# The head of a one-core encoder kernel: weight vector ahead of the root, the root by a diagonal in the transposing products

## The chip, the cores and the metric

The kernel runs on one core of a Trainium2 chip. The metric is the device time of one launch in microseconds, as the median of the timed runs.

## The reference

One layer of an encoder trunk on 512 tokens of width 1024, all float32. The change touches only its first step and the start of the second:

```python
def rms_norm(x, g):
    xf = x.astype(jnp.float32)
    y = xf * lax.rsqrt(jnp.mean(xf * xf, axis=-1, keepdims=True) + EPS)
    return (y * g.astype(jnp.float32)).astype(x.dtype)

h = rms_norm(x, g_mix)
proj = h @ w_in      # conv input, q, k, v, indexer q / k / head weights, two gates
...                  # conv branch; top-128 sparse attention chosen by the indexer; merge; w_out
x = x + mixer
h = rms_norm(x, g_ffn)
x = x + hier_moe(h)  # 32 experts, one group of 8 per token, 2 experts in it
return rms_norm(x, g_final)
```

## The kernel before

The 512 tokens are four blocks of 128 rows. ScalarE squares each block as it lands, GpSimd takes the root, VectorE multiplies the block by root and weight vector, and TensorE transposes it by the identity into PSUM. ScalarE and VectorE then split the transposed block into a rounded high part and the rest, `h_hi` and `h_lo`. Each projection is a unit of 8 steps in k with three products each (high by high, high by low, low by high). The weight of a unit is split in the same way: the high part on ScalarE (`split_hi`), the rest on GpSimd (`split_lo`). Unit 0 (40 columns: indexer key and head weights) waits for its weight's rest and for all eight pieces of `h_lo`; the indexer's top-k on VectorE, the attention and the experts follow from the units.

Of the kernel before, what the change touches and what calls it, by code (L numbers as in the profile page):

```python
# [23 lines left out]
ALU = mybir.AluOpType  # L24
ACT = mybir.ActivationFunctionType
AX = mybir.AxisListType.X

P = 128
# [31 lines left out]
def spread(ap, axis, n):  # L60

    shape = list(ap.shape)
    shape.insert(axis, n)
    return ap.unsqueeze(axis).to_broadcast(shape)


def build(nc, x, g_mix, w_in, conv_w, conv_b, conv_ln_g, conv_ln_b, w_conv_out, w_attn_out, w_out,
          rel_bias, g_ffn, w_gr, b_gr, w_er, b_er, w_e_gate, w_e_up, w_e_down, g_final, out):
    _, T, D = x.shape
    TB = T // P  # L70
    KD = D // P
# [20 lines left out]
    NSMALL = ID + IH  # L92
# [7 lines left out]
    with ExitStack() as ctx:  # L100
# [6 lines left out]
        bank = [ctx.enter_context(nc.psum_tensor(f"bank{i}", [P, BANK], F32)) for i in range(8)]  # L107
# [18 lines left out]
        hrow = r1[:, 0:4096].rearrange("p (b n) -> p b n", b=TB)  # L126
# [3 lines left out]
        xr = sb("x_rows", [P, TB, D])  # L130
# [11 lines left out]
        h_hi = part("h_hi", [P, KD, T], r0_at + 4 * 8192)  # L142
        h_lo = part("h_lo", [P, KD, T], r1_at + 4 * 4096)
# [6 lines left out]
        gflat = gates[:, :, :].rearrange("p k n -> p (k n)")  # L150
# [18 lines left out]
        glu = glu_room[:, 0:CC * (PAD + T)].rearrange("p (c n) -> p c n", c=CC)  # L169
        bm = sb("bm", [P, 4, T])  # L170
        score, work = bm[:, 2, :], bm[:, 3, :]
        ring = bm
        xg = vrow[:, :, :].rearrange("p b n -> p (b n)")
        kTf = kT[:, :, :].rearrange("p g n -> p (g n)")
# [7 lines left out]
        ident = sb("ident", [P, P])  # L182
        ones = sb("ones", [P, P])
        ones_b = sb("ones_b", [P, P], BF16)
# [12 lines left out]
        gmix = gflat[:, 4096:5120]  # L197
# [4 lines left out]
        ss = sb("ss", [P, 3, TB])  # L202
        rs = sb("rs", [P, 3, TB])
# [14 lines left out]
        def piece(words):  # L218
# [51 lines left out]
        ld_x = [sem(f"ld_x{b}") for b in range(TB)]  # L270
        ld_rows = sem("ld_rows")
        ld_gmix = sem("ld_gmix")
# [17 lines left out]
        st_out = sem("st_out")  # L290
        zeroed = sem("zeroed")

        names = """consts_ready ss_done var_ready rstd_ready h_ready cv_mm cv_ev xt_mm hhi_ready hlo_ready
            g_ready w_hi w_lo unit_mm unit_ev index_lo glu_done conv_step vt_mm vt_ev ix_mm ix_relu ix_acc
            mask_ready conv_ready ln_mm yc_ready sq_ready lnvar_ready lnstd_ready diag_ready z_ready silu_ready s_hi s_lo
            qk_mm lg_done nm_ready ex_done ri_ready p_ready pt_mm pt_ev pv_mm ot_ev o_hi o_lo gate_ready branch_ev
# [4 lines left out]
        S = {n: sem(n) for n in names}  # L301
# [31 lines left out]
        def unit_part(u, part_):  # L333

            raw = unit_raw(u)
            k, n = raw.shape[1], raw.shape[2]
            if u >= WO1:

                q, r = divmod(u - WO1, 2)
                return (o_part, s_part)[q][:, r, 2 * part_:2 * part_ + 2, :]  # L340
            return w_part[:, u % 2, part_, 0:k * n].rearrange("p (k n) -> p k n", k=k)
# [200 lines left out]
        def _(pool):  # L542
            g = nc.gpsimd
# [21 lines left out]

            for b in range(TB):

                pool.wait_ge(S["var_ready"], b + 1)
                g.tensor_tensor(rs[:, 0, b:b + 1], ss[:, 0, b:b + 1], mhalf[:], ALU.pow)\
                    .then_inc(S["rstd_ready"], 1)  # L570
# [59 lines left out]
            for n, r in enumerate(place_rank):  # L630
                last = g.memset(place_of[:, n:n + 1], float(r))
# [77 lines left out]
        def _(pe):  # L709
            mm = nc.tensor.matmul  # L710
            tr = nc.tensor.transpose
            pe.wait_ge(S["consts_ready"], 1)
            def transpose_rows(rows, ready, mm_sem, ev_sem, banks, after=None):

                for b in range(TB):
                    pe.wait_ge(ready, b + 1)
                    view = rows[:, b, :].rearrange("p (q k) -> p k q", k=KD)
                    for kh in range(2):
                        n = 2 * b + kh
                        if n >= len(banks):  # L720
                            pe.wait_ge(ev_sem, n - len(banks) + 1)
                        for kk in range(4):
                            last = tr(bank[banks[n % len(banks)]][:, kk * P:(kk + 1) * P], view[:, 4 * kh + kk, :],
                                      ident[:])
                        last.then_inc(mm_sem, 1)
                    if after and b:
                        after(b - 1)
                if after:
                    after(TB - 1)

            transpose_rows(hrow, S["h_ready"], S["xt_mm"], S["hlo_ready"], (4, 5, 6, 7))
            pe.wait_ge(S["hlo_ready"], 2 * TB)

            def products(out_, a_parts, b_parts, start, stop):

# [20 lines left out]
            def project(u):  # L756

                k_steps(u, range(KD))

            def index_products(group):  # L760

                b, hb = 1 + group // 2, group % 2
                n = P * (b + 1)
                for i in range(4):
                    turn = 4 * group + i
                    if turn >= 4:
                        pe.wait_ge(S["ix_relu"], turn - 3)
                    rows = slice(32 * i, 32 * i + 32)
                    products(bank[2 + i][:, 0:n], [qi_part[rows, p, hb, b * P:(b + 1) * P] for p in range(2)],
                             [ki_part[rows, p, 0:n] for p in range(2)], True, True).then_inc(S["ix_mm"], 1)  # L770

            for u in range(4):
                project(u)

            for b in range(TB):
                last = tr(bank[7][:, b * IH:(b + 1) * IH], wiT[:, b * P:(b + 1) * P], ident[0:IH, 0:IH])
# [9 lines left out]
            for c in range(CC):  # L786
                last = tr(bank[7][:, c * (TAPS + 3):(c + 1) * (TAPS + 3)], cvrow[:, c * P:(c + 1) * P],
                          ident[0:TAPS + 3, 0:TAPS + 3])
            last.then_inc(S["cv_mm"], 1)
            pe.wait_ge(S["unit_ev"], 5)  # L790
            for b in range(TB):
                last = tr(bank[6][:, b * P:(b + 1) * P], vT[:, b * P:(b + 1) * P], ident[:])
# [137 lines left out]
            for u in range(WO0, WO1):  # L930
                pe.wait_ge(S["w_lo"], u + 1)
                pe.wait_ge(S["m_lo"], 2 * (u - WO0) + 2)
                for b in range(TB):
                    for kk in range(2):
                        last = merged_products(0, b, u, kk)
# [68 lines left out]
            for b in range(TB):  # L1004
                last = mm(bank[3][:, 0:NE], ones_b[:], Mb[:, b, :], start=(b == 0), stop=(b == TB - 1))
# [4 lines left out]
            for b in range(TB):  # L1010
                for c in range(4):
                    half, e = divmod(c, 2)
# [80 lines left out]
            for b in range(TB):  # L1093
                last = tr(bank[5][:, b * P:(b + 1) * P], col_w[:, b, :], ident[:])
# [31 lines left out]
        def _(act):  # L1126
# [3 lines left out]
            def split_hi(u):  # L1130

                if u == 0:
                    act.wait_ge(ld_small, 16)
                elif u < AO0:
                    p = (u - 1) // 2
                    act.wait_ge(ld_win[p % 2], 16 * (p // 2) + 16)
                elif u < CO0:
                    act.wait_ge(ld_wao, 16)
                elif u < WO0:
                    act.wait_ge(ld_wco, 16)  # L1140
                else:
                    act.wait_ge(ld_wout[(u - WO0) // 4], 16)
                if u >= WO1:
                    act.wait_ge(S["unit_mm"], CO0 if u < WO1 + 2 else WO0)
                elif u >= 2:
                    act.wait_ge(S["unit_mm"], u - 1)
                a(unit_part(u, 0), unit_raw(u), ACT.Copy).then_inc(S["w_hi"], 1)  # L1147
# [40 lines left out]
                    a(relu[:, turn % 8, 0:n], bank[2 + i][:, 0:n], ACT.Relu).then_inc(S["ix_relu"], 1)  # L1188


            for b in range(TB):
                act.wait_ge(ld_x[b], 16)
                a(gflat[:, b * D:(b + 1) * D], xr[:, b, :], ACT.Square, accum_out=ss[:, 0, b:b + 1])\
                    .then_inc(S["ss_done"], 1)

            for n in range(2 * TB):
                if n == 4:
                    split_hi(0)
                    split_hi(1)
                act.wait_ge(S["xt_mm"], n + 1)  # L1200
                b, kh = n // 2, n % 2
                a(h_hi[:, 4 * kh:4 * kh + 4, b * P:(b + 1) * P],
                  bank[4 + n % 4][:].rearrange("p (k n) -> p k n", k=4), ACT.Copy).then_inc(S["hhi_ready"], 1)
            act.wait_ge(S["ss_done"], TB)
            for u in range(4):
                step(u)
# [241 lines left out]
        def _(dve):  # L1448
# [9 lines left out]
            def mean_square(which, b):  # L1458

                dve.wait_ge(S["ss_done"], TB * which + b + 1)  # L1460
                v.tensor_scalar(ss[:, which, b:b + 1], ss[:, which, b:b + 1], 1.0 / D, EPS, ALU.mult, ALU.add)\
                    .then_inc(S["var_ready"], 1)


            dve.wait_ge(ld_gmix, 16)

            def h_low(n):

                dve.wait_ge(S["hhi_ready"], n + 1)
                b, kh = n // 2, n % 2  # L1470
                at_ = (slice(None), slice(4 * kh, 4 * kh + 4), slice(b * P, (b + 1) * P))
                v.tensor_tensor(h_lo[at_], bank[4 + n % 4][:].rearrange("p (k n) -> p k n", k=4),  # L1472
                                h_hi[at_].bitcast(F32), ALU.subtract).then_inc(S["hlo_ready"], 1)

            mean_square(0, 0)
            for b in range(TB):
                if b + 1 < TB:
                    mean_square(0, b + 1)
                dve.wait_ge(S["rstd_ready"], b + 1)
                v.scalar_tensor_tensor(hrow[:, b, :], xr[:, b, :], rs[:, 0, b:b + 1], gmix, ALU.mult, ALU.mult)\  # L1480
                    .then_inc(S["h_ready"], 1)
                if b >= 2:
                    h_low(2 * b - 4)
                    h_low(2 * b - 3)
            for n in range(2 * TB - 4, 2 * TB):
                h_low(n)

            dve.wait_ge(ld_relb, 16)
# [455 lines left out]
```

## Time and profile before

| | |
|---|---|
| median of 3 runs | 647.61 us (645.27 to 648.2) |
| profiled execution: its time, its span | 645.91 us, 644.1 us |
| TensorE busy | 570.9 us (89% of the span) |
| VectorE, ScalarE, GpSimd busy | 346.7, 223.5, 292.7 us |
| chain that ended last, by engine | PE 65%, DVE 18%, DMA 8%, ACT 4% |
| granted TensorE clock, whole span | 0.97 |

In the profile PE is TensorE's products and PEld its weight loads, DVE is VectorE, ACT is ScalarE, POOL is GpSimd. L723 is line 723 of the kernel. The chain of waits is followed back from the last instruction, at each step to what released it. The timeline lists instructions by their start.

### The profile page before, as it was taken

What the parts mean: (1) busy time and instruction counts of PE and PEld (TensorE: products, weight loads), DVE (VectorE), ACT (ScalarE), POOL (GpSimd) and SP (SyncE); (2) the same over time, 40 slices, a digit from 0 to 9 for tenths busy, and PEclk for the clock granted to TensorE, in tenths of its full rate; (3) what the DMA queues carried; (4) which work ended last, traced back from release to release, by engine and by line L of the source; (5) the groups of instructions that cost most, each with busy time, mean ns of one, the idle gap of its engine ahead of it and who ended that gap; (6) DMA issues with size and microseconds to landing.
All of it is one profiled execution on the core that took longest, in us unless ns stands there. A gap on an engine that the chain in (4) does not pass through costs nothing.

```text
span 644.1 us, 12498 instructions
## 1 busy us (share of the span) xinstructions
PE 570.9 (89%) x4408; PEld 377.4 (59%) x4411; DVE 346.7 (54%) x852; ACT 223.5 (35%) x420; POOL 292.7 (45%) x468
## 2 busy tenths in 40 slices
PE   2899999999999998999999986887698888988981
PEld 2677788877666675877788833443344444444430
DVE  4518999999979897359613386111121122112156
ACT  6445333244755674464334121111011111111222
POOL 5344344459997431344570004544244444454431
PEclk9999999999999999899999789899899999999996
DMA  9132732622222006820849889999999999999963
GB/s 299 36 106 67 224 103 66 141 66 67 66 66 66 1 1 203 320 104 28 325 154 385 287 312 389 376 411 404 409 408 383 407 409 407 407 408 406 400 271 131
DMA packets 66549, 153.24 MB, mean 238 GB/s; under 512 B 14066, under 2 KB 30450, under 8 KB 66510
## 3 DMA queue, kind: packets, MB, share of 16 engines
q1 hardware_dynamic: 61246, 144.09, 60.8%
q0 software_dynamic: 5120, 8.13, 3.4%
q10 hardware_dynamic: 144, 0.52, 0.3%
q8 instruction: 22, 0.36, 0.2%
q14 instruction: 17, 0.14, 0.1%
HBM read 145.11 MB, written 16.27 MB: 251 GB/s over the span
## 4 chain that ended last, share of the span: by engine, by line
PE 65%; DVE 18%; DMA 8%; ACT 4%; issue 3%; POOL 1%; SPq 0%; DVEq 0%; POOLq 0%; ACTq 0%
PE bank L738 28%; PE bank L1058 15%; PE bank L1078 8%; DVE bm L1523 5%; DVE m L1522 4%; DMA region<-in_w_e_down 3%; DVE conv_buf L1514 3%; PE bank L816 2%; PE bank L1022 2%; PE bank L849 2%; DMA region<-expert_rows 1%; PE bank L965 1%; PE bank L837 1%; PE bank L1068 1%; DVE mask_b L1806 1%
## 5 line engine op out<-in xcount | busy, mean ns | idle before, releaser
L595 POOL TENSOR_TENSOR w_part<-region,w_part 128x1024 fp32r<-128x1024 f32 (+1 forms) x52 | 109.7, 2110 | 145.2 <-ACT w_part L1147 145.2
L738 PE MATMUL bank<-h_hi,w_part 128*128 128x512 f32 (+1 forms) x528 | 173.0, 397 | 1.7 <-DVE h_lo L1472 1.7
L738 PEld LDWEIGHTS bank<-h_hi,w_part 128*128 128x128 f32 (+1 forms) x528 | 98.0, 186 | 28.4 <-issue 4.9
L738 PE MATMUL bank<-h_lo,w_part 128*128 128x512 f32 (+1 forms) x264 | 103.1, 390 | 0.0
L1058 PE MATMUL bank<-region,kT 128*32 128x256 f32 x1408 | 86.6, 401 | 10.7 <-DMA region<-in_w_e_up 6.0
L1806 DVE TENSOR_TENSOR mask_b<-mask_b,bank 128x128 f32<-128x128 f32 x30 | 8.6, 288 | 151.4 <-ACT mask_b L1404 151.4
L1147 ACT ACTIVATE w_part<-region 128x1024 fp32r<-128x1024 f32 (+1 forms) x52 | 48.0, 925 | 104.5 <-PE bank L738 104.4
L645 POOL TENSOR_TENSOR carrier<-mhalf 128x1 f32<-128x1 f32 x183 | 33.9, 203 | 104.4 <-ACT qT L1409 87.3
L1058 PEld LDWEIGHTS bank<-region,kT 128*32 128x32 f32 x1408 | 49.0, 115 | 53.2 <-issue 23.7
L1557 DVE SCALAR_TENSOR_TENSOR bank<-glu,cv,bank 128x256 f32<-128x256 f32 x196 | 78.6, 479 | 0.0
L738 PEld LDWEIGHTS bank<-h_lo,w_part 128*128 128x128 f32 (+1 forms) x264 | 49.1, 186 | 9.6
L1078 PE MATMUL bank<-region,mask_b 128*32 128x512 f32 x352 | 42.3, 598 | 1.8 <-DVE mask_b L1810 1.4
L1404 ACT ACTIVATE mask_b<-bank 128x128 f32<-128x128 f32 x30 | 8.3, 278 | 100.6 <-PE bank L1058 100.6
L660 POOL DMA_INDIRECT bm<-h_rows,gi x34 | 36.2, 1065 | 5.0 <-issue 0.4
L699 POOL DMA_INDIRECT expert_rows<-qT,si x30 | 31.0, 1033 | 13.9 <-issue 13.7
L1409 ACT ACTIVATE qT<-bank 128x512 f32 (+1 forms) x28 | 16.7, 598 | 56.1 <-PE bank L1078 56.1
L1058 PE MATMUL bank<-gates,kT 128*32 128x256 f32 x512 | 29.2, 380 | 0.9 <-issue 0.7
L1068 PE MATMUL bank<-ident,mask_b 128*128 128x128 f32 x30 | 9.8, 328 | 20.9 <-DVE mask_b L1806 20.9
L603 POOL TENSOR_SCALAR bm<-glu,cv 128x512 f32<-128x512 f32 x17 | 26.6, 1566 | 0.9
L1058 PEld LDWEIGHTS bank<-gates,kT 128*32 128x32 f32 x512 | 17.3, 110 | 15.6 <-issue 7.1
L1522 DVE MAX8 m<-bm 128x8 f32<-128x256 f32 (+2 forms) x45 | 25.3, 561 | 1.5
L738 PE MATMUL bank<-o_part,w_part 128*128 128x512 f32 x96 | 25.1, 420 | 0.7 <-POOL w_part L595 0.7
(287 smaller groups left out, 876.7 us busy)
## 6 DMA issues: line engine op xcount, KB each, us to landing
region<-in_w_e_gate SPq DMA_DIRECT2D x44, 512.0 KB, 14.3
region<-in_w_e_up SPq DMA_DIRECT2D x44, 512.0 KB, 14.9
region<-in_w_e_down SPq DMA_DIRECT2D x22, 1024.0 KB, 18.6
region<-in_w_in SPq DMA_DIRECT2D x16, 1024.0 KB, 6.1
gates<-in_w_e_gate SPq DMA_DIRECT2D x20, 512.0 KB
gates<-in_w_e_up SPq DMA_DIRECT2D x20, 512.0 KB
conv_buf<-in_w_e_down SPq DMA_DIRECT2D x8, 1024.0 KB
expert_rows<-glu SPq DMA_DIRECT2D x1, 4096.0 KB, 19.6
```

Source lines behind the costliest of these rows:

```text
L595: g.tensor_tensor(unit_part(u, 1), unit_raw(u), unit_part(u, 0).bitcast(F32), ALU.subtract)\
L603: link(g.tensor_scalar(bm[:, 1, :], glu[:, c, j:j + T], cv[:, c, j:j + 1], None, ALU.mult))
L645: ins = g.tensor_tensor(carrier[:, n:n + 1], mhalf[:], mhalf[:], ALU.add)
L660: g.indirect_dma_start(out=ring[:, u, :], out_offset=None, in_=h2_halves, in_offset=bass.IndirectOffsetOnAxis(ap=gi1[:, u:u + 1], axis=0), ...
L699: g.indirect_dma_start(out=y_halves, out_offset=bass.IndirectOffsetOnAxis(ap=si1[:, q:q + 1], axis=0), in_=ys[:, q, :], in_offset=None, bo ...
L738: last = mm(out_, a_parts[p], b_parts[q], start=start and x_ == 0, stop=stop and x_ == 2)
L1058: last = mm(bank[0][32 * c:32 * c + 32, 0:FF], xTs[:, k, at_:at_ + 32], w_gu[slot][:, e, :, half, k, j * P:(j + 1) * P], start=(half == 0 ...
L1078: last = mm(bank[2][32 * c:32 * c + 32, :], hidT[:, at_:at_ + 32], w_dn[slot][:, e, j, n * BANK:(n + 1) * BANK], start=(j == 0), stop=(j = ...
L1147: a(unit_part(u, 0), unit_raw(u), ACT.Copy).then_inc(S["w_hi"], 1)
L1522: link(v.max(m8[:], src[:, 0:n]))
L1523: link(v.match_replace(work[:, 0:n], m8[:], src[:, 0:n], NEG))
L1557: ins = v.scalar_tensor_tensor(out_, shifted, cv[:, c, j:j + 1], so_far, ALU.mult, ALU.add)
```

## The change

VectorE multiplies blocks 0 to 2 by the weight vector alone, as the rows land; GpSimd does block 3. VectorE puts each block's root on a diagonal (`rdiag`), and TensorE's products by that diagonal transpose and scale the block in one go. The pieces go through six banks where they went through four. ScalarE squares block 3 after the first two evictions, and does `split_hi(1)` after all of them. Unit 0 runs in two halves of 256 tokens: the first waits for four pieces of `h_lo`, the second for all eight. At the start TensorE does 16 products of ones, whose result is not used.

```diff
--- before.py
+++ after.py
@@ -169,6 +169,7 @@
         glu = glu_room[:, 0:CC * (PAD + T)].rearrange("p (c n) -> p c n", c=CC)
         bm = sb("bm", [P, 4, T])
         score, work = bm[:, 2, :], bm[:, 3, :]
+        rdiag = bm[:, 1, :].rearrange("p (b n) -> p b n", b=TB)
         ring = bm
         xg = vrow[:, :, :].rearrange("p b n -> p (b n)")
         kTf = kT[:, :, :].rearrange("p g n -> p (g n)")
...
@@ -565,6 +566,10 @@
 
             for b in range(TB):
 
+                if b == TB - 1:
+                    pool.wait_ge(ld_gmix, 16)
+                    pool.wait_ge(ld_x[b], 16)
+                    g.tensor_tensor(hrow[:, b, :], xr[:, b, :], gmix, ALU.mult).then_inc(S["h_pool"], 1)
                 pool.wait_ge(S["var_ready"], b + 1)
                 g.tensor_tensor(rs[:, 0, b:b + 1], ss[:, 0, b:b + 1], mhalf[:], ALU.pow)\
                     .then_inc(S["rstd_ready"], 1)
@@ -710,26 +715,24 @@
             mm = nc.tensor.matmul
             tr = nc.tensor.transpose
             pe.wait_ge(S["consts_ready"], 1)
-            def transpose_rows(rows, ready, mm_sem, ev_sem, banks, after=None):
-
-                for b in range(TB):
-                    pe.wait_ge(ready, b + 1)
-                    view = rows[:, b, :].rearrange("p (q k) -> p k q", k=KD)
-                    for kh in range(2):
-                        n = 2 * b + kh
-                        if n >= len(banks):
-                            pe.wait_ge(ev_sem, n - len(banks) + 1)
-                        for kk in range(4):
-                            last = tr(bank[banks[n % len(banks)]][:, kk * P:(kk + 1) * P], view[:, 4 * kh + kk, :],
-                                      ident[:])
-                        last.then_inc(mm_sem, 1)
-                    if after and b:
-                        after(b - 1)
-                if after:
-                    after(TB - 1)
-
-            transpose_rows(hrow, S["h_ready"], S["xt_mm"], S["hlo_ready"], (4, 5, 6, 7))
-            pe.wait_ge(S["hlo_ready"], 2 * TB)
+            for _ in range(16):
+                mm(bank[0][:].rearrange("p (r n) -> p r n", r=4), ones_b[:], spread(ones_b[:], 1, 4),
+                   start=True, stop=True)
+            for b in range(TB):
+                if b < TB - 1:
+                    pe.wait_ge(S["h_ready"], b + 1)
+                else:
+                    pe.wait_ge(S["h_pool"], 1)
+                pe.wait_ge(S["rdiag_ready"], b + 1)
+                view = hrow[:, b, :].rearrange("p (q k) -> p k q", k=KD)
+                for kh in range(2):
+                    n = 2 * b + kh
+                    if n >= 6:
+                        pe.wait_ge(S["hlo_ready"], n - 5)
+                    for kk in range(4):
+                        last = mm(bank[2 + n % 6][:, kk * P:(kk + 1) * P], view[:, 4 * kh + kk, :], rdiag[:, b, :],
+                                  start=True, stop=True)
+                    last.then_inc(S["xt_mm"], 1)
 
             def products(out_, a_parts, b_parts, start, stop):
 
@@ -757,6 +760,18 @@
 
                 k_steps(u, range(KD))
 
+            def project_halves():
+
+                w = [unit_part(0, p) for p in range(2)]
+                pe.wait_ge(S["w_lo"], 1)
+                for half in range(2):
+                    pe.wait_ge(S["hlo_ready"], TB * (half + 1))
+                    cols = slice(half * 2 * P, (half + 1) * 2 * P)
+                    for k in range(KD):
+                        last = products(bank[0][0:NSMALL, cols], [w[0][:, k, :], w[1][:, k, :]],
+                                        [h_hi[:, k, cols], h_lo[:, k, cols]], k == 0, k == KD - 1)
+                last.then_inc(S["unit_mm"], 1)
+
             def index_products(group):
 
                 b, hb = 1 + group // 2, group % 2
@@ -769,7 +784,8 @@
                     products(bank[2 + i][:, 0:n], [qi_part[rows, p, hb, b * P:(b + 1) * P] for p in range(2)],
                              [ki_part[rows, p, 0:n] for p in range(2)], True, True).then_inc(S["ix_mm"], 1)
 
-            for u in range(4):
+            project_halves()
+            for u in range(1, 4):
                 project(u)
 
             for b in range(TB):
@@ -1188,19 +1204,25 @@
                     a(relu[:, turn % 8, 0:n], bank[2 + i][:, 0:n], ACT.Relu).then_inc(S["ix_relu"], 1)
 
 
-            for b in range(TB):
+            def x_square(b):
+
                 act.wait_ge(ld_x[b], 16)
-                a(gflat[:, b * D:(b + 1) * D], xr[:, b, :], ACT.Square, accum_out=ss[:, 0, b:b + 1])\
+                a(gflat[:, b % 3 * D:(b % 3 + 1) * D], xr[:, b, :], ACT.Square, accum_out=ss[:, 0, b:b + 1])\
                     .then_inc(S["ss_done"], 1)
 
+            for b in range(TB - 1):
+                x_square(b)
             for n in range(2 * TB):
+                if n == 2:
+                    act.wait_ge(S["ss_done"], 1)
+                    x_square(TB - 1)
                 if n == 4:
                     split_hi(0)
-                    split_hi(1)
                 act.wait_ge(S["xt_mm"], n + 1)
                 b, kh = n // 2, n % 2
                 a(h_hi[:, 4 * kh:4 * kh + 4, b * P:(b + 1) * P],
-                  bank[4 + n % 4][:].rearrange("p (k n) -> p k n", k=4), ACT.Copy).then_inc(S["hhi_ready"], 1)
+                  bank[2 + n % 6][:].rearrange("p (k n) -> p k n", k=4), ACT.Copy).then_inc(S["hhi_ready"], 1)
+            split_hi(1)
             act.wait_ge(S["ss_done"], TB)
             for u in range(4):
                 step(u)
@@ -1464,25 +1486,39 @@
 
             dve.wait_ge(ld_gmix, 16)
 
+            def scaled(b):
+
+                dve.wait_ge(ld_x[b], 16)
+                v.tensor_tensor(hrow[:, b, :], xr[:, b, :], gmix, ALU.mult).then_inc(S["h_ready"], 1)
+
+            def rstd_diag(b):
+
+                dve.wait_ge(S["rstd_ready"], b + 1)
+                v.tensor_scalar(rdiag[:, b, :], ident[:], rs[:, 0, b:b + 1], None, ALU.mult)\
+                    .then_inc(S["rdiag_ready"], 1)
+
             def h_low(n):
 
                 dve.wait_ge(S["hhi_ready"], n + 1)
                 b, kh = n // 2, n % 2
                 at_ = (slice(None), slice(4 * kh, 4 * kh + 4), slice(b * P, (b + 1) * P))
-                v.tensor_tensor(h_lo[at_], bank[4 + n % 4][:].rearrange("p (k n) -> p k n", k=4),
+                v.tensor_tensor(h_lo[at_], bank[2 + n % 6][:].rearrange("p (k n) -> p k n", k=4),
                                 h_hi[at_].bitcast(F32), ALU.subtract).then_inc(S["hlo_ready"], 1)
 
-            mean_square(0, 0)
-            for b in range(TB):
-                if b + 1 < TB:
-                    mean_square(0, b + 1)
-                dve.wait_ge(S["rstd_ready"], b + 1)
-                v.scalar_tensor_tensor(hrow[:, b, :], xr[:, b, :], rs[:, 0, b:b + 1], gmix, ALU.mult, ALU.mult)\
-                    .then_inc(S["h_ready"], 1)
-                if b >= 2:
-                    h_low(2 * b - 4)
-                    h_low(2 * b - 3)
-            for n in range(2 * TB - 4, 2 * TB):
+            dve.wait_ge(S["consts_ready"], 1)
+            for b in range(3):
+                scaled(b)
+                mean_square(0, b)
+                if b:
+                    rstd_diag(b - 1)
+            h_low(0)
+            h_low(1)
+            rstd_diag(2)
+            mean_square(0, 3)
+            h_low(2)
+            h_low(3)
+            rstd_diag(3)
+            for n in range(4, 2 * TB):
                 h_low(n)
 
             dve.wait_ge(ld_relb, 16)
```

## Rows read from the trace of the kernel before

**Rows 1.** Timeline of the first 20 us: start, us, engine, line, operation [idle before].

```profile
10.34 4.82 PE L723 MATMUL bank<-ident,region 128*128 128x128 f32 x24 [10.34 <-DVE region L1480]
13.56 0.29 POOL L571 TENSOR_SCALAR_AFFINE_SELECT before<-ones_b 128x128 bf16<-128x128 bf16 x1
...
15.49 3.68 DVE L1472 TENSOR_TENSOR h_lo<-bank,h_hi 128x512 fp32r<-128x512 f32 x6
...
16.21 0.87 POOL L595 TENSOR_TENSOR w_part<-gates,w_part 128x320 fp32r<-128x320 f32 x1
...
17.04 2.36 POOL L595 TENSOR_TENSOR w_part<-region,w_part 128x1024 fp32r<-128x1024 f32 x1
...
19.22 0.43 PE L738 MATMUL bank<-h_hi,w_part 128*40 128x512 f32 x1 [1.68 <-DVE h_lo L1472]
```

**Rows 2.** Chain of waits, first 90 us: start, us, what.

```profile
18.48 0.70 DVE h_lo L1472
...
19.22 22.08 PE bank L738 x96
```

More of the change, by code:

```diff
@@ L291, in build @@
         zeroed = sem("zeroed")
-        names = """consts_ready ss_done var_ready rstd_ready h_ready cv_mm cv_ev xt_mm hhi_ready hlo_ready
+        names = """consts_ready h_pool rdiag_ready ss_done var_ready rstd_ready h_ready cv_mm cv_ev xt_mm hhi_ready hlo_ready
             g_ready w_hi w_lo unit_mm unit_ev index_lo glu_done conv_step vt_mm vt_ev ix_mm ix_relu ix_acc
```

## The prediction

> Up to the first projection the kernel is bound by a relay: square, root, scale, transpose, split. It ends with the last piece of h_lo at 19.18 us, and unit 0 starts at 19.22 us; from there TensorE runs without a gap for 22.08 us [rows 2]. What the head saves should therefore reach the end nearly whole, and all that can be won is what unit 0 starts earlier.
>
> The change takes the root out of VectorE's scaling, so the first transposing products no longer wait until 10.34 us [rows 1]; I estimate 9.6 us. But ScalarE is still busy with squares, and the evictions are what follows. Squaring block 3 in between and split_hi(0) stay ahead of the last evictions, so I estimate the last piece of h_lo at 18.6 us instead of 19.18 us.
>
> GpSimd becomes as late. Before, its constants begin at 13.56 us and the rest of unit 0's weight at 16.21 us, 2.65 us later, taking 0.87 us [rows 1]. Now it also multiplies a block of 128x1024, for which the 2.36 us of the like-sized operation stands [rows 1], and its last root waits behind that. From about 12 us: 2.4 us product, 0.6 us root, 2.65 us constants, 0.87 us rest, so the weight is ready at about 18.5 us. Unit 0 starts near 18.6 us, 0.6 us earlier. Its halves make twice as many products of half the length; their extra loads and starts give back some 0.3 us. The first half can't gain from its early h_lo, since its weight comes no sooner than the second half's data.
>
> The sum is 0.3 to 0.6 us of 647.61 us, under 0.1%: no change that can be told from the spread of the runs. The strongest way to the other side is that GpSimd's product, beside a busy VectorE, takes twice the 2.36 us and its root and constants stretch likewise, so that unit 0 starts 3 us later than before, for 650.9 us [rows 1]. The way to a clear gain is that GpSimd does not hold the first half's weight and unit 0 starts near 15.5 us, for 643.9 us.
>
> Predicted: 647.2 us, range 644.8 to 649.0 us; faster by over 0.5% 0.11, within 0.5% 0.85, slower by over 0.5% 0.04.

## The result

The changed kernel takes 652.58 us (median of 8 runs, 651.18 to 653.99) against 647.65 us before (8 runs, 645.27 to 648.93): a ratio of 1.0078, 95% interval 1.0058 to 1.0099, so 3.8 to 6.4 us slower. The profiled execution has a span of 650.5 us (before 644.1 us).

The timeline of the changed kernel's head (start, us, engine, line, operation [idle before]), beside [rows 1]:

```profile
10.05 15.47 PE L733 MATMUL bank<-bm,region 128*128 128x128 f32 x64
...
11.70 2.36 POOL L572 TENSOR_TENSOR region<-x_rows,gates 128x1024 f32<-128x1024 f32 x1
...
16.54 0.29 POOL L576 TENSOR_SCALAR_AFFINE_SELECT before<-ones_b 128x128 bf16<-128x128 bf16 x1
...
19.20 0.86 POOL L600 TENSOR_TENSOR w_part<-gates,w_part 128x320 fp32r<-128x320 f32 x1
...
25.28 0.36 PE L741 MATMUL bank<-h_hi,w_part 128*40 128x256 f32 x1
...
26.20 0.69 DVE L1505 TENSOR_TENSOR h_lo<-bank,h_hi 128x512 fp32r<-128x512 f32 x1 [1.21 <-ACT h_hi L1223]
27.19 2.42 POOL L600 TENSOR_TENSOR w_part<-region,w_part 128x1024 fp32r<-128x1024 f32 x1 [7.13 <-ACT w_part L1163]
```

TensorE now works without a gap from 10.05 to 25.53 us on the transposing products. The transposes of before took 4.82 us for the first 24 and 1.22 us for the last 8, 6.04 us in all, with pauses between; the last 8 in the kernel before:

```profile
16.32 1.22 PE L723 MATMUL bank<-ident,region 128*128 128x128 f32 x8 [1.16 <-DVE h_lo L1472]
```

Unit 0 starts at 25.28 us, 6.06 us later than at 19.22 us.

The chain of waits of the changed kernel (start, us, what), beside [rows 2]:

```profile
3.91 6.10 PE bank L719 x16
10.01 0.04 issue
10.05 15.47 PE bank L733 x64
25.53 21.95 PE bank L741 x120
47.48 0.34 PE bank L792 x4
...
55.96 1.92 DVE conv_buf L1550
```

From unit 0's first product at 25.28 us to the end of its chain at 47.48 us are 22.20 us, against 22.08 us before. So the halves of unit 0 cost about 0.1 us, and nearly the whole delay lies ahead of them. It stays: VectorE's first sum of the indexer's scores starts at 55.96 us, 6.17 us later than in the kernel before:

```profile
49.79 1.90 DVE conv_buf L1514
```

The transposing instructions by line (duration in ns as minimum/median/maximum, then first and last start), first of the kernel before, then of the changed one:

```profile
L723 PEld LDWEIGHTS bank<-ident,region x32: 185/208/226, 10.3 to 17.2; 128*128 128x128 f32 x32
L723 PE MATMUL bank<-ident,region x32: 272/417/449, 10.3 to 17.3; 128*128 128x128 f32 x32
```

```profile
L733 PEld LDWEIGHTS bank<-bm,region x64: 313/336/337, 10.0 to 25.0; 128*128 128x128 f32 x64
L733 PE MATMUL bank<-bm,region x64: 400/402/475, 10.1 to 25.1; 128*128 128x128 f32 x64
```

Two things changed at once. The 32 float32 products in the program are 64 pairs of a load and a product in the trace, where the 32 transposes were 32 pairs; and each load takes 336 ns instead of 208 ns. One pair follows another after 15.47 / 64 = 0.24 us. The waits of ScalarE's and VectorE's evictions show who paid (engine, line, waited for: us in total, times, longest), first before the change, then after it:

```profile
ACT h_hi L1202 <- PE bank L723: 0.7, 3, 0.3
```

```profile
ACT h_hi L1223 <- PE bank L733: 9.7, 8, 1.9
DVE h_lo L1505 <- ACT h_hi L1223: 8.7, 8, 1.6
```

The evictions, which set the pace before, now wait for TensorE.

### The profile page after: what moved, and what is told of

It is laid out like the page before. It is cut to its first block, busy times and chain, and to the rows that moved or that the text cites. A ratio compares the mean times of both kernels' runs of the same rounds, so it can differ in the third digit from the quotient of the medians.

```text
span 650.5 us, 12651 instructions
## 1 busy us (share of the span) xinstructions
PE 588.5 (90%) x4482; PEld 394.6 (61%) x4483; DVE 349.7 (54%) x855; ACT 223.5 (34%) x420; POOL 293.4 (45%) x469
## 4 chain that ended last, share of the span: by engine, by line
PE 68%; DVE 17%; DMA 6%; ACT 4%; issue 3%; POOL 1%; SPq 0%; POOLq 0%; DVEq 0%; ACTq 0%
PE bank L741 28%; PE bank L1074 15%; PE bank L1094 8%; DVE bm L1559 5%; DVE m L1558 4%; DMA region<-in_w_e_down 3%; DVE conv_buf L1550 3%; PE bank L733 2%; PE bank L832 2%; PE bank L1038 2%; PE bank L865 2%; PE bank L981 1%; PE bank L853 1%; PE bank L1084 1%; DMA region<-expert_rows 1%
## 5 line engine op out<-in xcount | busy, mean ns | idle before, releaser
L741 PEld LDWEIGHTS bank<-h_hi,w_part 128*128 128x128 f32 (+1 forms) x544 | 99.9, 184 | 24.7 <-issue 4.9
L741 PE MATMUL bank<-h_lo,w_part 128*128 128x512 f32 (+1 forms) x272 | 104.6, 384 | 0.0
## 6 DMA issues: line engine op xcount, KB each, us to landing
expert_rows<-glu SPq DMA_DIRECT2D x1, 4096.0 KB, 18.5
```

The source lines that it names most:

```text
L741: last = mm(out_, a_parts[p], b_parts[q], start=start and x_ == 0, stop=stop and x_ == 2)
```

## The experiments

Theory A: the products by the diagonal are the loss. Theory B: the rest of the new head is. The later runs ask what makes such a product slow. Start of unit 0 and VectorE's first score sum are taken from each run's timeline and chain; before they stood at 19.22 and 49.79 us, after the change at 25.28 and 55.96 us. The ratios come with the runs; they can differ by about 0.001 from the quotient of the two medians.

**e1_transposes: the new head with transposes**

```diff
-  last = mm(bank[2 + n % 6][:, kk * P:(kk + 1) * P], view[:, 4 * kh + kk, :], rdiag[:, b, :],
-            start=True, stop=True)
+  last = tr(bank[2 + n % 6][:, kk * P:(kk + 1) * P], view[:, 4 * kh + kk, :], ident[:])
```

> The changed kernel, with the products by the diagonal turned back into transposes by the identity; the multiplication by the root is left out of the rows (the roots and diagonals are still computed and waited for). Theory A, the products by the diagonal are the loss (64 products 0.24 us apart, 15.47 us, where the 32 transposes took 6.04 us): the transposing part shrinks to 5 to 8 us, unit 0 starts at 18.5 to 20 us instead of 25.24 us, and the time is 646.5 to 648.5 us. Theory B, the rest of the new head is the loss (16 idle products, block 3 on GpSimd, the square between the evictions, the halves): unit 0 stays behind 23 us and the time at 651 to 653 us.

Measured: 646.71 us against 647.90 us, ratio 0.9994 (0.9973 to 1.0016). This run leaves the root out of the rows, so later values differ; the expert stage has the same 1,408 of its largest group of products as before, so the time can be compared. The 32 transposes took 5.8 us of TensorE. The timeline at unit 0:

```profile
17.50 0.86 POOL L600 TENSOR_TENSOR w_part<-gates,w_part 128x320 fp32r<-128x320 f32 x1
...
18.42 0.31 PE L741 MATMUL bank<-h_hi,w_part 128*40 128x256 f32 x1 [0.47 <-POOL w_part L600]
```

Unit 0 starts at 18.42 us, released by its weight's rest from GpSimd; the first score sum stands at 49.08 us. The loss goes when the products alone go. All the rest of the new head stays, and it is worth 0.8 us at unit 0 and nothing that the time shows.

**e2_diag_alone: the kernel before with the products by the diagonal**

```diff
...   # rdiag and its semaphore are set up as in the change
+  pe.wait_ge(S["rdiag_ready"], b + 1)
...
-  last = tr(..., view[:, 4 * kh + kk, :], ident[:])
+  last = mm(..., view[:, 4 * kh + kk, :], rdiag[:, b, :], start=True, stop=True)
...
+  v.tensor_tensor(hrow[:, b, :], xr[:, b, :], gmix, ALU.mult).then_inc(S["h_ready"], 1)
   dve.wait_ge(S["rstd_ready"], b + 1)
-  v.scalar_tensor_tensor(hrow[:, b, :], xr[:, b, :], rs[:, 0, b:b + 1], gmix, ALU.mult, ALU.mult)
-      .then_inc(S["h_ready"], 1)
+  v.tensor_scalar(rdiag[:, b, :], ident[:], rs[:, 0, b:b + 1], None, ALU.mult)
+      .then_inc(S["rdiag_ready"], 1)
```

> The kernel before, with the diagonal alone: VectorE multiplies by the weight vector and makes the diagonal, TensorE's products by the diagonal transpose; no idle products, no block on GpSimd, no halves, four banks, ScalarE's order as before. Theory A: 64 products about 0.24 us apart, unit 0 starts at 25 to 26 us, and the time is 652 to 654 us. Theory B: unit 0 starts at 18 to 20 us and the time is 647 to 648.5 us.

Measured: 655.77 us against 647.90 us, ratio 1.0129 (1.0093 to 1.0166), slower than forecast and slower than the whole change. The products take 15.51 us from 10.57 us on, as after the change. Unit 0, without halves, waits for the last piece of `h_lo` and starts at 27.49 us; its first products are 0.43 us apart. Windows of TensorE (stretch, us, busy (x), granted clock, DMA share, GB/s):

```profile
26.00:27.40 1.40, 0.08 (x1) 0.82 0.00 0
27.40:30.40 3.00, 2.91 (x7) 0.51 0.02 5
30.40:35.00 4.60, 4.60 (x21) 1.00 0.00 0
```

After 1.41 us of idling the granted clock is at 0.51, the level of 1.2 GHz, for 3 us, and the chain from unit 0 on takes 23.35 us instead of 22.08 us. The changed kernel has neither the wait nor this, as its first half starts ahead of the last pieces. Theory A stands. That it is the halves which soften the loss in the changed kernel is likely but not shown, as no run took them alone.

**e3_no_idle: the change without the idle products**

```diff
-  for _ in range(16):
-      mm(bank[0][:].rearrange("p (r n) -> p r n", r=4), ones_b[:], spread(ones_b[:], 1, 4),
-         start=True, stop=True)
```

> The changed kernel without the 16 idle products. Theory A: the first diagonal is ready at 9.91 us and the idle products ended at 10.01 us, so the first product starts no more than 0.1 us earlier, and the time stays at 651.5 to 653.5 us; if the first products of a rested TensorE are slower, unit 0 starts up to 1 us later. Theory B: without them the head gains, unit 0 starts before 23 us and the time is below 650 us.

Measured: 652.56 us against 647.90 us, ratio 1.0076 (1.0053 to 1.0100). The timeline:

```profile
9.94 15.49 PE L730 MATMUL bank<-bm,region 128*128 128x128 f32 x64 [9.94 <-DVE bm L1494]
```

The first product waits for the diagonal instead of the idle products, and 64 products take what they took. The idle products neither cost nor bring anything here.

**e4_rounded_products: rows and diagonal in the rounded type**

```diff
+  hrow = part("h_rows_r", [P, TB, D], r1_at)
...
+  bm_at = nc.sbuf_base - 4 * 4 * T
...
-  rdiag = bm[:, 1, :].rearrange("p (b n) -> p b n", b=TB)
+  rdiag = part("rdiag", [P, TB, P], bm_at + 4 * T)
```

`part` makes a tile of the rounded type at a given place.

> The changed kernel with the weighted rows and the diagonal kept in the rounded type (fp32r), so that the low part of the weighted rows is left out of the computation. Theory A, the loss is that a float32 product is two passes with a weight load each: 32 products instead of 64, the transposing part at most 8 us if each takes the same 0.24 us, unit 0 starts at 18.5 to 20 us, and the time is 646.5 to 648.5 us. If the pace of a 128-column product does not depend on the type, the transposing part stays at 15 us and the time at 652 us.

Measured: 646.49 us against 647.90 us, ratio 0.9987 (0.9966 to 1.0008). The products by line, and windows of TensorE:

```profile
L735 PEld LDWEIGHTS bank<-rdiag,h_rows_r x32: 312/337/340, 10.1 to 17.9; 128*128 128x128 f32 x32
```

```profile
10.00:14.00 4.00, 4.00 (x17) 1.00 1.12 333
14.00:18.40 4.40, 4.16 (x17) 0.73 0.67 202
18.40:20.00 1.60, 1.58 (x9) 0.50 0.04 12
20.00:22.70 2.70, 2.70 (x14) 0.50 0.00 0
22.70:25.00 2.30, 2.30 (x21) 0.96 0.03 7
```

The trace has 32 pairs instead of 64. They take 8.1 us, and unit 0 starts at 18.48 us. Halving the count is enough to bring the time back. But each load still takes 337 ns, and a pair still follows after 0.25 us: the pace is not float32's. What unit 0 gained on the kernel before, 0.74 us, is given back and more, as the clock stands at 0.50 for the first 4 us of it: the first score sum stands at 51.11 us, 1.32 us later than before.

**e5_unit_stride: neighbouring columns as weights**

```diff
-  view = hrow[:, b, :].rearrange("p (q k) -> p k q", k=KD)
+  view = hrow[:, b, :].rearrange("p (k q) -> p k q", k=KD)
```

> The changed kernel, with each product by the diagonal loading 128 neighbouring columns of the weighted rows, where the change loads every eighth column; the features come in another order, so all that follows is computed from other sums and only the head is read. If the pace of a product (0.24 us for each of 64) is set by loading weights with a stride of 8 elements, the loads of 0.336 us shorten to about 0.19 us (as the loads of unit 0's successors, 0.188 us), the transposing part falls from 15.47 us to 9 to 13 us, and unit 0 starts before 23 us. If it is the float32 product as such, that part stays at 15 to 15.6 us and unit 0 starts at 25 to 25.5 us.

Measured, in one run: its time of 642.0 us is not compared, as the expert stage has other tiles (1,280 of its largest group of products, before 1,408). The head:

```profile
L733 PEld LDWEIGHTS bank<-bm,region x64: 186/192/193, 9.9 to 17.6; 128*128 128x128 f32 x64
L733 PE MATMUL bank<-bm,region x64: 272/276/348, 10.0 to 17.7; 128*128 128x128 f32 x64
```

Still 64 pairs, but the loads take 192 ns instead of 336 ns, and the first 32 pairs take 3.73 us, 0.117 us each, half of the changed kernel's 0.24 us. All 64 take 7.5 us, less than the 9 us at which the forecast began. Unit 0 starts at 18.22 us. The stride of the loaded columns sets the pace.

**e6_sorted_rows: the same, with the whole computation kept**

```diff
+  def sorted_row(b):
+      return hrow[:, b, :].rearrange("p (k q) -> p q k", k=KD)
-  v.tensor_tensor(hrow[:, b, :], xr[:, b, :], gmix, ALU.mult).then_inc(S["h_ready"], 1)
+  v.tensor_tensor(sorted_row(b), xr[:, b, :].rearrange("p (q k) -> p q k", k=KD),
+                  gmix.rearrange("p (q k) -> p q k", k=KD), ALU.mult).then_inc(S["h_ready"], 1)
...   # GpSimd's block likewise; view as in the run before
```

> The changed kernel, with VectorE and GpSimd writing the weighted rows sorted (each feature to the place where the eight groups of 128 columns lie together), so that every product by the diagonal loads 128 neighbouring columns and the whole of the computation is kept. If the weight loads with a stride of 8 are the loss: 64 products about 0.12 us apart as in the run with neighbouring columns, unit 0 starts at 18 to 20 us if the sorted writes cost no more than the plain ones (1.22 us on VectorE, 2.36 us on GpSimd), and the time is 645.5 to 648.5 us. If the float32 product is the loss whatever its columns: 652 us. If the sorted writes take twice as long, unit 0 starts at 20 to 22 us and the time is 648.5 to 650.5 us.

Measured: 647.43 us against 647.72 us, ratio 1.0003 (0.9975 to 1.0031). The timeline:

```profile
6.55 1.98 DVE L1496 TENSOR_TENSOR region<-x_rows,gates 128x1024 f32<-128x1024 f32 x1 [6.55 <-DMA x_rows<-in_x]
...
11.12 4.07 PE L737 MATMUL bank<-bm,region 128*128 128x128 f32 x32 [1.97 <-DVE bm L1501]
...
13.47 2.38 POOL L576 TENSOR_TENSOR region<-x_rows,gates 128x1024 f32<-128x1024 f32 x1
...
16.08 3.81 PE L737 MATMUL bank<-bm,region 128*128 128x128 f32 x32 [0.89 <-DVE bm L1501]
...
19.23 0.86 POOL L604 TENSOR_TENSOR w_part<-gates,w_part 128x320 fp32r<-128x320 f32 x1
```

The sorted writes cost VectorE 1.98 us a block instead of 1.23 us and GpSimd nothing (2.38 us against 2.36 us). Unit 0 starts at 20.15 us and the first score sum at 50.80 us. With every float32 product kept and only the columns lying together, the loss is gone.

## Why the prediction was wrong

The prediction was no change, 647.2 us in a range of 644.8 to 649.0 us; the kernel took 652.58 us, 0.78% more than before.

The main cause is the products by the diagonal, to which the prediction gave no price at all. It let the transposing products begin earlier and in effect took their pace for that of the transposes they replace. In the changed kernel they take 15.47 us of TensorE without a gap, where 32 transposes took 6.04 us. Unit 0, the first projection, starts at 25.28 us instead of 19.22 us, and from there the delay passes on: 6.17 us at the first score sum of the indexer, 4.93 us between the medians. With the products turned back into transposes and all the rest of the change kept, the kernel took 646.71 us (ratio 0.9994, 0.9973 to 1.0016); the root is missing from the rows there, but the expert stage does as many products. With the products alone put into the kernel before, it took 655.77 us (ratio 1.0129, 1.0093 to 1.0166).

Why a product is slow was settled by three runs. Each float32 product in the program is two pairs of a load and a product in the trace, and each load takes every eighth column of the row block: 336 ns, one pair every 0.24 us. With neighbouring columns, and the same 64 pairs, a load takes 192 ns and a pair follows every 0.117 us; that run puts the features in another order, so only its head is compared. With the weighted rows written so that the columns lie together, the whole computation kept, the kernel took 647.43 us (ratio 1.0003, 0.9975 to 1.0031). Halving the count instead, with the rounded type, which leaves out the low part of the weighted rows, left the strided load at 337 ns and also brought the time back, to 646.49 us (ratio 0.9987, 0.9966 to 1.0008). So the loss is the product of two factors, twice as many loads and strided ones, and the removal of either is enough. The clock is no rival: in that run 16 strided pairs took 4.01 us at a granted clock of 1.00, and the next 16 took 4.07 us with the clock at 0.50 from about 16 us on, more than half of their time.

The Trainium skill, page "TensorE: Matmul & The Clock Gate", section "LDWEIGHTS (loading the stationary operand)", puts the time of a load at its number of columns / 1.2 in ns. An estimate by it is 107 ns for 128 columns. The pace with neighbouring columns, 0.117 us, comes near it, though the record of one such load lasts 192 ns; at the stride of eight the pace is 0.24 us and the record 336 ns, and the measurement decides. The Trainium skill's page "FP8 and Floating Point Precision", section "TensorE Precision Notes", counts four passes through the array for a true float32 product; the trace here shows two pairs of instructions for each, and not what a pair does inside.

Step by step:

- That the head is a relay which ends where unit 0 starts, and that its delay reaches the end nearly whole: right, with unit 0 later by 6.06 us and the median higher by 4.93 us (3.8 to 6.4 us by its interval).
- First transposing product at 9.6 us: it came at 10.05 us, behind a diagonal that was ready at 9.91 us and the products of ones until 10.01 us. With the products of ones left out the first came at 9.94 us and the kernel took 652.56 us, so they are no part of the loss.
- The last piece of `h_lo` at 18.6 us, with the evictions setting the pace: this is the step that failed, as it has no term for the products. The piece was done at 26.89 us (26.20 + 0.69), and the eight evictions on ScalarE waited 9.7 us for TensorE, where they waited 0.7 us before.
- Unit 0's weight ready at 18.5 us, held by GpSimd: right as a mechanism. With transposes it was ready at 18.36 us and released unit 0 at 18.42 us. In the changed kernel, with block 3's square held up behind slower products, it was ready at 20.06 us and no longer mattered.
- The halves give back 0.3 us (put in without a row) and cannot gain, since unit 0's weight comes no sooner than the last pieces: wrong on both. From unit 0's first product its chain took 22.20 us against 22.08 us, so they cost about 0.1 us. The first half started at 25.28 us, 1.6 us ahead of the last piece; with transposes it started at 18.42 us, 0.9 us ahead of a last piece done at 19.30 us, released by the weight.
- The strongest way to a slower kernel was put on a GpSimd product of twice 2.36 us; it took 2.36 us. The slower kernel came by TensorE.

## What to carry to other kernels

A transpose by the identity and a float32 product by a diagonal do not have the same price, though both are one line of 128 by 128: here 32 of the one took 6.04 us and 32 of the other 15.47 us. Before a scaling is moved into such a product, count the instructions that it becomes and look at the stride of the operand that is loaded as weights; neighbouring columns halved the time from one pair to the next. And work taken off an engine that waits is worth only what the next in line can use: with transposes in place of the products the new head gained 0.8 us at unit 0, where GpSimd's piece of the weight held it, and nothing in the time.

## What the runs showed of the hardware that was not expected

- A weight load of 128 float32 columns took 192 ns from neighbouring columns and 336 ns from every eighth, in float32 and in the rounded type alike (337 ns). The transposes read the same strided rows with loads of 208 ns (median), and 8 of them took 1.12 us at a granted clock of 1.00, where 8 products by the diagonal take a quarter of 15.47 us. Which of their operands is loaded the trace does not say, and no run here tried it.
- The granted clock fell to the level of 1.2 GHz in three runs in the middle of the head. With the products alone in the kernel before, it stood at 0.51 after an idle stretch of 1.41 us, and 512-column products came 0.43 us apart for 3 us. With the products turned back into transposes, it stood at 0.53 after 1.73 us without a product, and 16 transposes took 3.60 us where 8 had just taken 1.12 us. With rows and diagonal in the rounded type it fell at about 16 us, during the second 16 strided pairs (0.25 us apart, behind a pause of 0.24 us), and stood at 0.50 until 22.7 us, though TensorE was busy for 1.58 of 1.60 and 2.70 of 2.70 us of it. Neither an idle stretch of this length nor the strided loads explain it alone: before the change the clock stood at 1.00 right after an idle stretch of 1.68 us, and in the changed kernel it stayed at 1.00 through 15.47 us of strided pairs. What decides it stays open.
- The first of the changed kernel's products of ones came at the slow pace as well, with a granted clock shown as 1.00. Weight loads of the changed kernel (start, us; the issue in brackets is idle time ahead of the load):

```profile
8.16 0.15 PEld L719 LDWEIGHTS bank<-ones_b 128*128 128x128 bf16 x1 [0.28 <-issue]
...
8.58 0.15 PEld L719 LDWEIGHTS bank<-ones_b 128*128 128x128 bf16 x1 [0.27 <-issue]
...
8.98 0.53 PEld L719 LDWEIGHTS bank<-ones_b 128*128 128x128 bf16 x3 [0.25 <-issue]
```

One load every 0.42 us until 8.98 us, then three in 0.53 us: 512 columns in 0.42 us are 1.2 columns a nanosecond. The transposing products behind them gained nothing from these products of ones: with them left out, the 64 pairs took 15.49 us and the kernel 652.56 us.
